# A 29,568-instruction two-block kernel: products of 512 columns, and the second mixer's projections issued inside its attention

## The chip, the cores and the metric

One core of a Trainium2 chip runs the kernel. The metric is the device time of one execution in microseconds (us), as the median of several runs. Engines: PE (TensorE), DVE (VectorE), ACT (ScalarE), POOL (GpSimd), SP (SyncE, which here only issues the weights' transfers).

## What is computed

The reference runs two models in a row on 256 tokens of 1024 features, everything in float32. Cut to what matters:

```python
# block 1: two layers, i = 0, 1
u = x @ w_in                                  # layer 0: conv_w_in; layer 1: moba_w_in (1024 x 2560)
y_mix = conformer_conv(u)                     # layer 0
y_mix = causal_attention(q, k, v)             # layer 1: 12 heads of 64, one block of 256 keys
y_mem = memory_attention(q_mem, mem_k, mem_v) # 4 heads of 64, 256 memory keys, both layers
y = concat([y_mix, y_mem]) @ w_o[i]
x = layer_norm(ALPHA * x + y)
x = layer_norm(ALPHA * x + mixture_of_experts(x))  # 32 experts, all of whose weights are read
# block 2: two layers
h = rmsnorm(x)
proj = h @ w_in                  # among it q, k, v of the differential attention, u and v of the gating unit
mixed = sum(sigmoid(h @ w_merge[n]) * (o_n @ w_branch[n]) for n in range(3))
x = x + mixed @ w_out
x = x + (silu(h @ w_ffn1) * (h @ w_ffn3)) @ w_ffn2
```

## The kernel before, in words

Each engine's program is written out by hand in order: `pe_all`, `act_all`, `dve_all`, `pool_all`, `sp_all` (L3165 to L3247) call one function per stage. An engine counts up a semaphore with each instruction, and others wait for that count (`wait_ge`), so an engine never passes an instruction that waits.

**Products in two halves.** A float32 operand is split into a rounded half (hi) and the rest (lo), and a product is made of three: hi x hi, lo x hi, hi x lo. Weights come by SP transfers in **units** of up to 128 x 4096 floats into a ring of four slots (`unit`, L245), and are cut into **pieces** of 2048 floats a partition (`cut`, `dense`, `wide`, L251 to L274). ACT rounds a piece in two halves (L427), DVE subtracts (L432). Only two pieces of halves exist at a time: a piece's split waits until PE has used the piece two before it. A slot is free again when its unit's last piece is split. `a_next(feed, i)` and `v_next(feed, i)` (L436 to L440) issue the splits up to piece i + 1 at the place where they are called.

**Two product helpers.** `p_feat` (L449) holds 128 columns of weights and streams 256 tokens. `p_toks` (L487) holds 128 tokens and streams a piece's 256 weight columns: eight row groups c, three products each (L498 to L500). A piece is either 8 row groups x 256 columns (cut by "n") or 4 row groups x 512 columns (cut by "a").

**Second mixer** (`pe_moba`, L1161, `act_moba`, `dve_moba`). x is transposed; then come 12 `p_feat` for q and k, 6 `p_toks` for v, 2 `p_feat` for the memory queries (pieces 0 to 9), and only then eight attention jobs of two heads each, in `p_attend` (L676): scores (L583, L585 for the mask), maximum on DVE (L596), exponential on ACT (L607), normalising on DVE (L628, L632), transposes on PE (L648), their copies on ACT (L659), values on PE (L669), and the result's two halves on DVE (L570, L572). The scores of job i + 2 are issued around the transposes of job i. Six jobs are causal, the last two read the memory. q is copied by ACT (L1196), k by DVE (L1222, L1223). **Out-projection** (`pe_out`, L1242; `dve_out`, L1306): eight groups of 256 columns in the order WO_ORDER, each added to x by DVE (L1315), with statistics; then the raw x is transposed (`pe_raw`) and the router's logits are computed (`pe_logits`).

**Expert stage.** 96 weight units of 2 MB stream through eight slots: the ring and four extra ones that overlay the mixer's memory. The first extra slot is loaded after the named product of `after` (L3230), the other three after the out-projection's last group; each further load waits for PE's products on the slot's previous unit. L1609 are the gate and up products, L1653 the down products.

**Block 2.** The differential attention (`pe_diff`, L2646) has the gating unit's projections as fill (`pe_sgu_in`, L2700): values of the attention `dv` (L2600) and of the gating unit `sv` (L2707) by `p_toks`, in two groups of 256 columns for each of two token tiles. The merge (`pe_merge`, L2867) ends in the out-projection `wout` in groups of 256 columns (L2890 to L2895); DVE adds them to x (L2983), takes statistics (L540) and makes the scale of the norm (L2077), with which PE folds x into the feed-forward's operand (L2086). The feed-forward (`pe_ffn`, L3022) runs `p_wide` (L462): one weight tile against both token halves at once, 512 columns (L470); its down products (L3042 to L3044) hold 128 tokens and stream 512 columns.

## Time and profile before

| | us |
|---|---|
| three runs, median (lowest to highest) | 2206.97 (2206.37 to 2208.34) |
| the profiled execution's own time | 2208.19 |
| its span, first to last instruction | 2206.3 |
| PE busy | 2084.1 (94%) |
| DVE busy | 1128.3 (51%) |
| ACT busy | 773.3 (35%) |
| POOL busy | 62.8 (3%) |
| DMA over the span | 600.25 MB, mean 272 GB/s |

Times in rows are from the span's start. A busy time of PE includes modelled ends of products, and successive products overlap: the distance of two starts, not the duration, is what a product costs. The granted clock is given as a share of 2.4 GHz. "ring<-in_w_up" is a transfer of expert weights into a ring slot; ps is any accumulator bank.

### The profile page before, as it was taken

To read this page: it belongs to the slowest core of one execution; us is meant where nothing else is said; L and a number is where in the kernel's file an instruction comes from. 1 tells how busy PE (TensorE), PEld (TensorE's weight loads), DVE (VectorE), ACT (ScalarE), POOL (GpSimd) and SP (SyncE) were. 2 spreads that over 40 slices of the span, in tenths; PEclk is the share of its full clock that TensorE was granted. 3 is DMA by queue.
4 is the path that set the end of the run, shared out by engine and by line. 5 is a ranking of instruction groups with operands and counts; after the bars stand their busy time and mean duration, and the time that the engine had idled before them with its cause. 6 is when DMAs were issued, how large, how long until landed. Compare 5 with 4: busy or idle time off the path is not lost.

```text
span 2206.3 us, 29568 instructions
## 1 busy us (share of the span) xinstructions
PE 2084.1 (94%) x12352; PEld 1470.8 (67%) x12352; DVE 1128.3 (51%) x1967; ACT 773.3 (35%) x1468; POOL 62.8 (3%) x96
## 2 busy tenths in 40 slices
PE   8989999999979899999999799999999999999998
PEld 7974433333358644333344588999888889999887
DVE  5964332222256543222222667567674676667665
ACT  4751111011035411101110355644654465544552
POOL 3000000000000000000000000011000000010000
PEclk9999999999989999999999899999999999999999
DMA  8628999999974389999999653454554724554552
GB/s 270 217 91 359 429 427 427 427 427 427 425 298 177 131 358 427 427 427 428 427 427 425 233 196 101 148 180 161 191 175 169 246 78 140 173 191 163 191 187 80
DMA packets 130251, 600.25 MB, mean 272 GB/s; under 512 B 6029, under 2 KB 26641, under 8 KB 103745
## 3 DMA queue, kind: packets, MB, share of 16 engines
q1 hardware_dynamic: 125808, 590.37, 67.8%
q10 hardware_dynamic: 3072, 6.74, 0.8%
q0 software_dynamic: 1232, 1.19, 0.4%
q8 instruction: 101, 1.65, 0.3%
q14 instruction: 38, 0.30, 0.0%
HBM read 597.22 MB, written 1.05 MB: 271 GB/s over the span
## 4 chain that ended last, share of the span: by engine, by line
PE 76%; DMA 16%; DVE 5%; ACT 2%; issue 1%; SPq 0%; DVEq 0%; ACTq 0%
PE ps L1609 12%; DMA ring<-in_w_up 10%; PE ps L470 7%; PE ps L1653 7%; PE ps L456 6%; PE ps L457 6%; PE ps L458 6%; DMA rx<-in_w_up 5%; PE ps L469 3%; PE ps L498 2%; PE ps L499 2%; PE ps L500 2%; PE ps L583 2%; PE ps L978 2%; PE ps L1538 1%; PE ps L3042 1%
## 5 line engine op out<-in xcount | busy, mean ns | idle before, releaser
L432 DVE TENSOR_TENSOR CL<-ring,CH 128x1024 fp32r<-128x1024 f32 x284 | 333.6, 1214 | 198.3 <-ACT CH L427 196.9
L1609 PE MATMUL ps<-ring,ARM 128*64 128x512 f32 x1024 | 352.4, 606 | 25.6 <-DMA ring<-in_w_up 19.7
L1609 PE MATMUL ps<-rx,ARM 128*64 128x512 f32 x1024 | 352.8, 606 | 22.5 <-DMA rx<-in_w_up 13.5
L427 ACT ACTIVATE CH<-ring 128x1024 fp32r<-128x1024 f32 x284 | 283.5, 1046 | 127.2 <-PE ps L3044 57.3
L1627 DVE TENSOR_TENSOR ARM<-ARM,ps 128x512 f32<-128x512 f32 x32 | 22.0, 688 | 438.8 <-PE ps L1609 438.8
L470 PE MATMUL ps<-XTHL,CH 128*128 128x512 f32 x704 | 240.6, 396 | 0.0
L1609 PEld LDWEIGHTS ps<-ring,ARM 128*64 128x64 f32 x1024 | 112.9, 139 | 181.4 <-issue 143.3
L1609 PEld LDWEIGHTS ps<-rx,ARM 128*64 128x64 f32 x1024 | 114.4, 139 | 174.3 <-issue 135.8
L456 PE MATMUL ps<-XTHL,CH 128*128 128x256 f32 x752 | 219.5, 292 | 0.0
L458 PE MATMUL ps<-XTHL,CL 128*128 128x256 f32 x752 | 212.7, 283 | 0.0
L457 PE MATMUL ps<-XTHL,CH 128*128 128x256 f32 x752 | 212.6, 283 | 0.0
L1682 ACT ACTIVATE YHe<-ps,ARM 128x512 fp32r<-128x512 f32 x64 | 44.0, 687 | 374.8 <-PE ps L1653 374.8
L1653 PE MATMUL ps<-ring,ARM 128*64 128x512 f32 x512 | 171.7, 599 | 1.6 <-DVE ARM L1432 1.6
L1653 PE MATMUL ps<-rx,ARM 128*64 128x512 f32 x512 | 172.1, 599 | 0.0
L469 PE MATMUL ps<-XTHL,CL 128*128 128x256 f32 x616 | 171.8, 279 | 0.0
L456 PEld LDWEIGHTS ps<-XTHL,CH 128*128 128x128 f32 x752 | 144.0, 192 | 3.5 <-issue 3.1
L457 PEld LDWEIGHTS ps<-XTHL,CH 128*128 128x128 f32 x752 | 144.1, 192 | 1.4 <-issue 1.0
L458 PEld LDWEIGHTS ps<-XTHL,CL 128*128 128x128 f32 x752 | 144.0, 192 | 0.0
L470 PEld LDWEIGHTS ps<-XTHL,CH 128*128 128x128 f32 x704 | 125.8, 188 | 23.8
L1695 DVE SCALAR_TENSOR_TENSOR YLe<-ps,ARM,YHe 128x512 fp32r<-128x512 f32 x64 | 48.0, 751 | 163.7 <-ACT YHe L1682 163.7
L469 PEld LDWEIGHTS ps<-XTHL,CL 128*128 128x128 f32 x616 | 116.1, 189 | 4.1
L1653 PEld LDWEIGHTS ps<-ring,ARM 128*64 128x64 f32 x512 | 51.8, 137 | 80.5 <-issue 78.4
(441 smaller groups left out, 3954.0 us busy)
## 6 DMA issues: line engine op xcount, KB each, us to landing
rx<-in_w_gate SPq DMA_DIRECT2D x34, 2048.0 KB, 24.7
ring<-in_w_up SPq DMA_DIRECT2D x32, 2048.0 KB, 26.2
ring<-in_w_gate SPq DMA_DIRECT2D x30, 2048.0 KB, 25.6
ring<-in_w_down SPq DMA_DIRECT2D x30, 2048.0 KB, 26.6
ring<-in_w_ffn SPq DMA_DIRECT2D x30, 2048.0 KB, 8.1
rx<-in_w_up SPq DMA_DIRECT2D x28, 2048.0 KB, 27.1
rx<-in_w_down SPq DMA_DIRECT2D x26, 2048.0 KB, 27.1
ring<-in_w_in SPq DMA_DIRECT2D x14, 2048.0 KB, 8.6
```

Source lines behind the costliest of these rows:

```text
L427: a.e.activation(pc.hi[:, cs], pc.ap[:, cs], ACT.Copy).then_inc(act_done, a.put("hi", pc.k, q))
L432: v.e.tensor_tensor(pc.lo[:, cs], pc.ap[:, cs], pc.hi[:, cs].bitcast(F), ALU.subtract).then_inc(dve_done, v.put("lo", pc.k, q))
L456: p.e.matmul(o, pc.hi[:, c, n0:n0 + 128], src[0][:, c, :], start=c == 0, stop=False)
L457: p.e.matmul(o, pc.hi[:, c, n0:n0 + 128], src[1][:, c, :], start=False, stop=False)
L458: m = p.e.matmul(o, pc.lo[:, c, n0:n0 + 128], src[0][:, c, :], start=False, stop=c == nk - 1)
L469: p.e.matmul(b[:, 0:256], pc.lo[:, c, n0:n0 + 128], XT[0][:, c, :], start=False, stop=False)
L470: m = p.e.matmul(b, pc.hi[:, c, n0:n0 + 128], XTHL[:, c, :], start=c == 0, stop=c == 7)
L498: p.e.matmul(o, xh, pc.hi[:, c, :], start=first and c == cs[0], stop=False)
L499: p.e.matmul(o, xl, pc.hi[:, c, :], start=False, stop=False)
L1609: i = p.e.matmul(b[64 * x:64 * x + 64, :], m.XG[:, c, s0 + 64 * x:s0 + 64 * x + 64], us[x].ap[:, c, :], start=c == 0, stop=c == 7)
L1653: i = p.e.matmul(b[64 * x:64 * x + 64, :], ht[:, c, 64 * x:64 * x + 64], us[x].ap[:, c, n * 512:n * 512 + 512], start=c == 0, stop=c == 3)
L1695: v.e.scalar_tensor_tensor(m.Y[1][:, k], tile("down", l, pair, n), weight(l, pair), m.Y[0][:, k].bitcast(F), ALU.mult, ALU.subtract).then_ ...
```

## The change

The weights of the second mixer are loaded in nine units instead of seven and reordered: memory queries first, then q, k, v of the last third of the heads, then q, k, v of the other two thirds. The memory jobs come first. Eight iterations each issue on PE one q and one k projection (the last two: the first half of the out-projection's row groups), the transposes of job i, the scores of job i + 2, in odd iterations two v groups, and the values of job i - 1. ACT and DVE are interleaved to match. The out-projection of the second mixer, `dv`, `sv` and `wout` use a new helper `p_rows`, which streams a piece of 4 row groups x 512 columns into a full bank of 512; DVE's additions, statistics and copies there are of 512 columns too. `sp_all` ties the first extra slot of layer 1 to ("v", 2, 1), the last v product, and the other three to ("wo1", 1, 1). Nothing in the diff touches the feed-forward.

The diff, cut to its core:

```diff
-                    wide(I["moba_w_in"][0], 0, 2560)
-                for n in range(0, 1024, 512):
-                    dense(rows(I["w_o"][l], n, n + 512), 8, 512)
+                    w = I["moba_w_in"][0]
+                    for n in (2304, 512, 1280, 2048):
+                        wide(w, n, n + 256)
+                    qkv = [unit(major(w, n, n + 512), 8, 512) for n in (0, 768, 1536)]
+                    for n in (0, 256):
+                        for u in qkv:
+                            cut(u, u.ap[:, :, n:n + 256])
+                if l == 0:
+                    for n in range(0, 1024, 512):
+                        dense(rows(I["w_o"][l], n, n + 512), 8, 512)
+                else:
+                    both = [unit(rows(I["w_o"][l], n, n + 512), 8, 512) for n in (0, 512)]
+                    for c in (4, 0):
+                        for u in both:
+                            cut(u, u.ap[:, c:c + 4, :])
...
-            for lo, hi in ((768, 1280), (1304, 2840), (3352, 3864), (2840, 3352)):
-                wide(w, lo, hi)
+            wide(w, 768, 1280)
+            wide(w, 1304, 2328)
+            for lo in (2328, 3352):
+                wide(w, lo, lo + 512, "a")
+            wide(w, 2840, 3352)
...
+        def p_rows(key, pc, t, src, c0, bank=None, ready=None, first=False, last=False, cs=range(4)):
+
+
+            o = take(key, bank) if first else tile(*key)
+            for c in cs:
+                xh, xl = (s[:, c0 + c, t * 128:t * 128 + 128] for s in src)
+                p_half(pc, c)
+                if ready:
+                    p.wait_ge(dve_done, v.at(*ready(c0 + c)))
                 p.e.matmul(o, xh, pc.hi[:, c, :], start=first and c == cs[0], stop=False)
...
+        moba_jobs = [Job(("mem", 1, j), QM[1][:, j, :], MK[:, j, :, :], False, buf1[j]) for j in range(2)]
+        moba_jobs += [Job(("moba", j), MQ[:, j, :], MKP[:, j, :, :], True, buf1[j % 2]) for j in range(6)]
...
-        chain(moba_jobs, [moba_value(j) for j in range(6)] + [mem_value(j) for j in range(2)], 4)
-        for j in range(8):
-            moba_jobs[j].part = j
+        chain(moba_jobs, [mem_value(j) for j in range(2)] + [moba_value(j) for j in range(6)])
+        for i, part in enumerate((6, 7, 4, 5, 0, 1, 2, 3)):
+            moba_jobs[i].part = part
+            moba_jobs[i].need, moba_jobs[i].need_a = (("k", i - 2), ("q", i - 2)) if i > 1 else (None, ("qm", i))
...
         def pe_moba():
...
+            def out(i):
+                if i > 1:
+                    p.wait_ge(dve_done, v.at("v", (i - 2) // 2, 0))
+                    p.wait_ge(act_done, a.at("v", (i - 2) // 2, 1))
+                j = jobs[i]
+                p_values(j, take(("out", j.tag), 5), True, True).then_inc(pe_done, p.put("out", j.tag))
+
             p_transposed("x1", X, x_ready)
             p.wait_ge(dve_done, v.at("x1", 1, 4))
-            for n in range(12):
-                if n % 2 == 0:
-                    pc = p_piece("mix1", n // 2)
-                p_feat(("qk", n), pc, (n % 2) * 128, MIX[1][1])
-            for k in range(3):
-                pc = p_piece("mix1", 6 + k)
-                for t in range(2):
-                    p_toks(("v", k, t), pc, t, MIX[1][1])
-            pc = p_piece("mix1", 9)
             for j in range(2):
-                p_feat(("qm", j), pc, j * 128, MIX[1][1])
-
+                p_feat(("qm", j), p_piece(f, 0), j * 128, x)
             p.wait_ge(act_done, a.at("mask"))
-            p.wait_ge(act_done, a.at("qm", 1))
-            p.wait_ge(dve_done, v.at("v", 2, 0))
-            p_attend(moba_jobs, p_head_out(1))
+            p_scores(jobs[0])
+            p_scores(jobs[1], (0,))
+            for i in range(8):
+                if i < 6:
+                    for n, q in enumerate("qk"):
+                        p_feat((q, i), p_piece(f, 1 + 3 * (i // 2) + n), (i % 2) * 128, x, bank=6 + n)
+                else:
+                    for t in range(2):
+                        pe_moba_out(i - 6, t, 4, (6 + t, 1 + t)[i - 6])
+                if i == 0:
+                    p_scores(jobs[1], (1,))
+                p_turned(jobs[i])
+                if i < 6:
+                    p_scores(jobs[i + 2])
+                    if i % 2:
+                        for t in range(2):
+                            p_toks(("v", i // 2, t), p_piece(f, 3 + 3 * (i // 2)), t, x, bank=6 + t)
+                if i:
+                    out(i - 1)
+            pe_moba_out(0, 0, 0, None, (0, 1))
+            out(7)
+
+        def pe_moba_out(n, t, c0, bank=None, cs=range(4)):
+            p_rows(("wo1", n, t), p_piece("mix1", W_O[1] + n + (0 if c0 else 2)), t, tuple(eights(x) for x in MIX[1][2]), c0, bank,
+                   lambda c: ("y1", c), first=c0 == 4, last=c0 == 0 and cs[-1] == 3, cs=cs)
...
+            a_next(f, 1)
+            a_exp(jobs[0])
+            for i in range(8):
+                if i:
+                    a_turned(jobs[i - 1])
+                if i < 7:
+                    a_exp(jobs[i + 1])
+                if i < 6:
+                    a.wait_ge(pe_done, p.at("q", i))
+                    a.e.activation(MQ[:, i, :], tile("q", i)[:, 0:256], ACT.Copy, scale=SCALE).then_inc(act_done, a.put("q", i))
+                    if i % 2:
+                        k = i // 2
+                        a_next(f, 2 + 3 * k)
+                        a_next(f, 3 + 3 * k)
+                        a_plain(MVV[:, 1, 256 * k:256 * k + 256], tile("v", k, 1)[:, 0:256], "v", k, 1)
+                        a_next(f, 4 + 3 * k)
+                else:
+                    a_next(f, 5 + i)
+            a_turned(jobs[7])
...
+            v_next(f, 1)
+            v_max(jobs[0])
+            v_max(jobs[1], (0,))
+            for i in range(8):
+                v_normed(jobs[i])
+                if i < 6:
+                    b = tile("k", i)
+                    v.wait_ge(pe_done, p.at("k", i))
                     v.wait_ge(pool_done, g.at("zero moba"))
-                    v.e.tensor_copy(MKP[0:64, n - 6, 0, :], b[0:64, 0:256])
-                    v.e.tensor_copy(MKP[64:128, n - 6, 1, :], b[64:128, 0:256]).then_inc(dve_done, v.put("qk", n))
-            for k in range(3):
-                v_next("mix1", 6 + k)
-                v.wait_ge(pe_done, p.at("v", k, 0))
-                v.e.tensor_copy(MVV[:, 0, 256 * k:256 * k + 256],
-                                tile("v", k, 0)[:, 0:256]).then_inc(dve_done, v.put("v", k, 0))
-            v_next("mix1", 9)
-            v_attend(moba_jobs, v_head_out(1))
+                    v.e.tensor_copy(MKP[0:64, i, 0, :], b[0:64, 0:256])
+                    v.e.tensor_copy(MKP[64:128, i, 1, :], b[64:128, 0:256]).then_inc(dve_done, v.put("k", i))
+                if i == 0:
+                    v_max(jobs[1], (1,))
+                k = i // 2
+                if i < 6 and i % 2:
+                    v_next(f, 2 + 3 * k)
+                if i < 6:
+                    v_max(jobs[i + 2])
+                    if i % 2:
+                        v_next(f, 3 + 3 * k)
+                        v_plain(MVV[:, 0, 256 * k:256 * k + 256], tile("v", k, 0)[:, 0:256], "v", k, 0)
+                        v_next(f, 4 + 3 * k)
+                else:
+                    v_next(f, 5 + i)
+                if i:
+                    v_head_out(1)(jobs[i - 1])
+            v_head_out(1)(jobs[7])
...
+            if l:
+                pe_moba_out(0, 0, 0, None, (2, 3))
+                pe_moba_out(1, 0, 0)
+                pe_moba_out(0, 1, 0)
+                pe_raw(l, 0)
+                pe_moba_out(1, 1, 0, None, (0, 1))
+                pe_logits(l, 0)
+                pe_moba_out(1, 1, 0, None, (2, 3))
...
+            if l:
+                for n, t in ((0, 0), (1, 0), (0, 1), (1, 1)):
+                    dve_added(l, n, t, 512)
...
-                p_toks(("dv", l, k, t), p_piece(f"in{l}", DIFF + 4 + k), t, XT, bank=B_FILL + t)
+                p_rows(("dv", l, t), p_piece(f"in{l}", DIFF + 4 + k), t, XT, 4 * k, B_FILL + t, first=k == 0,
+                       last=k == 1)
...
+            for n, t, c0 in WOUT_ORDER:
+                p_rows(("wout", l, n, t), p_piece(f, PIECE[6][2 * n + c0 // 4]), t, ms_, c0,
+                       ready=lambda c: (f"mixed{l}", c), first=c0 == 0, last=c0 == 4)
...
+        WOUT_ORDER = [(0, 0, 0), (0, 1, 0), (0, 0, 4), (0, 1, 4), (1, 0, 0), (1, 0, 4), (1, 1, 0), (1, 1, 4)]
...
+            v_next(f, PIECE[6][1])
+            for n in range(2):
+                for t in range(2):
+                    if (n, t) == (0, 1):
+                        v_next(f, PIECE[6][2])
+                    if (n, t) == (1, 1):
+                        v_next(f"ffn{l}", -1)
+                    xs = X[:, t, n * 512:n * 512 + 512]
+                    v.wait_ge(pe_done, p.at("wout", l, n, t))
+                    v.own()
+                    v.e.tensor_tensor(xs, xs, tile("wout", l, n, t), ALU.add).then_inc(dve_done, v.put("wout", l, n, t))
+                    v_stats("stats", t, n, 2, xs)
+                    if n:
+                        v_rms(f"merge norm{l}", t, 2)
+                        v_scale(f"merge norm{l}", t)
...
         def sp_all():
-            after = {(l, i): (f"wo{l}", 3, 1) if i else (("u", 11), ("qm", 1))[l] for l in range(2) for i in range(4)}
+            after = {(l, i): (("wo0", 3, 1), ("wo1", 1, 1))[l] if i else (("u", 11), ("v", 2, 1))[l] for l in range(2)
+                     for i in range(4)}
```

## Rows read from the trace of the kernel before

**Rows 1.** From the page: shares of the chain by engine; a product group of the feed-forward
```profile
PE 76%; DMA 16%; DVE 5%; ACT 2%; issue 1%; SPq 0%; DVEq 0%; ACTq 0%
...
L470 PE MATMUL ps<-XTHL,CH 128*128 128x512 f32 x704 | 240.6, 396 | 0.0
```

**Rows 2.** Stretches: length, busy PE, PEld, DVE, ACT, POOL; clock; DMA share, GB/s
```profile
701.72:738.54 36.82, 31.57 (x163) 18.43 (x161) 23.65 (x64) 25.91 (x86) 0.00 (x0) 0.91 0.42 172
...
782.74:1241.00 458.26, 426.17 (x1980) 178.72 (x1980) 129.94 (x199) 49.98 (x81) 0.00 (x0) 0.98 0.99 417
1245.00:1504.00 259.00, 255.90 (x2002) 239.39 (x2003) 172.67 (x320) 140.56 (x302) 14.81 (x22) 0.99 0.45 152
```

**Rows 3.** The chain that ended last: start, us, what
```profile
1180.96 26.36 DMA ring<-in_w_up
```

**Rows 4.** Timeline of SP's issues, 620 to 900 us
```profile
702.03 0.34 SPq L3243 DMA_DIRECT2D rx<-in_w_gate  x1
...
765.31 0.91 SPq L3243 DMA_DIRECT2D rx<-in_w_gate  x2
786.43 0.33 SPq L3243 DMA_DIRECT2D rx<-in_w_up  x1
```

**Rows 5.** Two source lines in a stretch: duration min/median/max, first and last start
```profile
L500 PE MATMUL ps<-CL,MXH x51: 278/283/283, 1513.1 to 1531.1; 128*128 128x256 f32 x51
...
L3044 PE MATMUL ps<-CL,FH x58: 389/389/389, 1671.2 to 1709.9; 128*128 128x512 f32 x58
```

**Rows 6.** Timeline of PE in the merge's out-projection
```profile
1512.45 0.28 PE L500 MATMUL ps<-CL,MXH 128*128 128x256 f32 x1
1512.77 0.39 PE L498 MATMUL ps<-CH,MXH 128*128 128x256 f32 x1
```

**Rows 7.** Durations on DVE and ACT: timelines, and one group of 701.72 to 738.54
```profile
627.56 0.69 DVE L540 BATCH_NORM_STATS2 SM<-X 128x6 f32<-128x512 f32 x1
...
667.48 0.42 DVE L1222 COPY ARm<-ps 64x256 f32<-64x256 f32 x1 [1.27 <-PE ps L458]
...
668.57 2.36 DVE L432 TENSOR_TENSOR WLm<-ring,WHm 128x1024 fp32r<-128x1024 f32 x2 [0.23 <-ACT WHm L427]
...
650.48 2.00 ACT L427 ACTIVATE WHm<-ring 128x1024 fp32r<-128x1024 f32 x2
...
L607 ACT ACTIVATE ARm<-ps,SM 128x256 f32<-128x256 f32 (+1 forms) x32 | 13.5, 444 | 0.5 <-DVE SM L596 0.4
...
1532.97 0.43 DVE L540 BATCH_NORM_STATS2 SM<-X 128x6 f32<-128x256 f32 x1
```

**Rows 8.** Timeline of PE in the attention of the second mixer
```profile
704.10 0.59 PE L583 MATMUL ps<-ARm 128*128 128x256 f32 x2
...
705.63 0.59 PE L583 MATMUL ps<-ARm 128*128 128x256 f32 x2
...
707.32 0.86 PE L648 MATMUL ps<-CST,ARm 128*128 128x128 f32 x3
...
709.87 0.89 PE L648 MATMUL ps<-CST,ARm 128*128 128x128 f32 x6
710.70 0.87 PE L669 MATMUL ps<-ARm 128*64 128x256 f32 x8
711.50 0.48 PE L583 MATMUL ps<-ARm 128*128 128x256 f32 x1
...
719.05 1.98 PE L583 MATMUL ps<-MK,ARm 128*128 128x512 f32 x4
...
735.09 3.63 PE L669 MATMUL ps<-ARm,MV 128*64 128x256 f32 x16
```

**Rows 9.** A wait of PE (timeline); two stretches with columns as in rows 2
```profile
728.68 0.45 PE L648 MATMUL ps<-CST,ARm 128*128 128x128 f32 x1 [2.01 <-DVE ARm L632]
...
728.40:731.80 3.40, 3.12 (x16) 2.35 (x16) 0.66 (x3) 1.19 (x2) 0.00 (x0) 0.51 0.01 2
...
735.20:738.60 3.40, 3.40 (x16) 1.62 (x16) 0.85 (x2) 3.37 (x6) 0.00 (x0) 0.50 0.02 5
```

More of the change, by code:

```diff
@@ L366, in program @@
             for n in range(0, 1024, 512):
-                dense(rows(I["w_out_2"][l], n, n + 512), 8, 512)
+                dense(rows(I["w_out_2"][l], n, n + 512), 8, 512, "a")
             begin(f"ffn{l}", CV)
@@ L497, in p_toks @@
                     between()
+                p.e.matmul(o, xh, pc.hi[:, c, :], start=first and c == cs[0], stop=False)
+                p.e.matmul(o, xl, pc.hi[:, c, :], start=False, stop=False)
+                m = p.e.matmul(o, xh, pc.lo[:, c, :], start=False, stop=last and c == cs[-1])
+            m.then_inc(pe_done, p.put(*key))
+            p.name("piece", pc.k)
+        def p_rows(key, pc, t, src, c0, bank=None, ready=None, first=False, last=False, cs=range(4)):
[5 more added lines that the diff above has]
+                    p.wait_ge(dve_done, v.at(*ready(c0 + c)))
                 p.e.matmul(o, xh, pc.hi[:, c, :], start=first and c == cs[0], stop=False)
@@ L1326, in dve_out, with dve_added, dve_variance @@
             v.name("end", "mix", l)
-        def dve_variance(l, t):
-            st = small("stats", 48).rearrange("p (t k s) -> p t k s", t=2, k=4)
+        def dve_added(l, n, t, w):
+            xs, parts = X[:, t, n * w:n * w + w], 1024 // w
+            v.wait_ge(pe_done, p.at(f"wo{l}", n, t))
+            v.own()
+            v.e.scalar_tensor_tensor(xs, xs, ALPHA, tile(f"wo{l}", n, t)[:, 0:w], ALU.mult,
+                                     ALU.add).then_inc(dve_done, v.put(f"wo{l}", n, t))
+            v_stats("stats", t, n, parts, xs)
+            if n == parts - 1:
+                dve_variance(l, t, parts)
+            if l and (n, t) == (0, 1):
+                dve_shift(l, 0)
+        def dve_variance(l, t, parts):
+            st = small("stats", 12 * parts).rearrange("p (t k s) -> p t k s", t=2, k=parts)
             mv, s = small(f"mv{t}", 2), small(f"sd{t}", 1)
```

149 lines of the change are left out of this document (49 added, 100 removed).

## The prediction

> **What bounds the kernel now.** The page first [rows 1]: the chain that ended last is 76% tensor engine (PE) and 16% DMA. So there are two regimes, and the table of stretches separates them [rows 2]. From 782.74 to 1241 us, the second expert stage, the DMA share is 0.99 at 417 GB/s: the weights' stream is the limit. From 1245 to 1504 us (most of block 2's first layer) PE is busy in 255.9 of 259 us, so the number of PE products and their spacing set the time. Between the two expert stages lies the second mixer, whose attention (701.72 to 738.54) has 5.3 us of idle PE and 0.91 of the clock.
>
> Does time won in the mixer survive a stage that DMA bounds? The stream's start decides. In the chain the wait for a transfer still stands at the stage's end (26.36 us from 1180.96) [rows 3]. The SP queue [rows 4] shows what lets the stream run: eight slots are filled ahead (the first issue at 702.03, the last two at 765.31, when the out-projection has ended), and the ninth load is issued only at 786.43, when the first expert's products release a slot. PE's first expert product is at 782.74, where the stretch begins. An expert stage that begins x us earlier therefore starts its steady stream x us earlier and ends x us earlier, if the eight slots are full by then.
>
> **What is in the change.** Its title speaks of three parts. The feed-forward with both halves as one operand is already in the kernel before: L470 runs 704 products of 512 columns [rows 1] and the diff touches nothing there. I price it at nothing, with no cover needed, as no instruction changes. Two parts remain.
>
> **Part 1: 512 columns instead of 256.** In the out-projection of the merge, 51 starts of L500 lie between 1513.1 and 1531.1 us, each one product in three: 18.0 / 150 = 0.120 us a product of 256 columns. For 512 columns with the same kind of operands (token tiles stationary, weights moving), L3044 has 58 starts from 1671.2 to 1709.9: 38.7 / 171 = 0.2263 us [rows 5]. Two narrow products against one wide: 0.240 - 0.2263 = 0.0137 us won per pair. Per layer of block 2 the values of the differential attention and of the gating unit have 96 products each and the out-projection 192: 384 become 192. Two layers: 384 pairs x 0.0137 = 5.3 us. The mixer's out-projection: 192 become 96, 1.3 us.
>
> What the row gives is 13.7 ns. A rule speaks against it: the Trainium skill, page "TensorE: Matmul & The Clock Gate", section "Back-to-back issue gap", states a warm gap of N/2.4 + 2.5 ns, which would save only 2.5 ns per pair, an estimate of 1.2 us for all 480 pairs instead of 6.6. The trace's 120 ns at 256 columns disagrees with its 109.
>
> Edges of this part. The merge's out-projection today stalls where it needs the last mixed halves of VectorE (DVE): the products of 1512.45 and 1512.77 are 0.32 apart instead of 0.12 [rows 6]; with three smaller such waits it is 0.5 us a layer. The new order has 24 wide products (5.4 us) before it needs the fifth row group, enough to pass these waits: 0.5 us won. At its end DVE adds and takes statistics over 512 columns instead of 256 (statistics 0.69 against 0.43 [rows 7], the add alike), so the last scale comes 0.5 us later. PE meanwhile folds the first tile; I put half of the 0.5 on the path, 0.3 lost. Net 0.2 a layer, 0.4 in all. The evacuations of dv and sv merge (two narrow into one wide, some 0.3 us more each time), wanted some 7 us later, behind the next fill's products; without that cover they would cost those 0.3 each. Part 1 in block 2: 5.3 + 0.4 = **5.7 us**.
>
> **Part 2: projections inside the attention.** The work does not shrink: still 480 products at 0.12, and eight jobs. What can go is PE's waiting. Pure PE time of a causal job: scores 704.10 to 705.63 = 1.53, transposes 709.87 to 710.70 = 0.83, values 710.70 to 711.50 = 0.80: 3.16 us [rows 8]. A memory job: scores 1.98 as busy time, 1.7 by starts; transposes eight against a causal job's six, 1.1; values 3.63 for two jobs at half clock, so 0.9 each: 3.7. Sum 6 x 3.16 + 2 x 3.7 = 26.4, against 36.8 taken. So **10.4 us** is wait and half clock: two waits of 2.0 us for normalising the last two jobs (one stands in [rows 9]), some 0.5 in each other job, and PE at 0.50 and 0.51 of its clock from 728.4 to 731.8 and from 735.2 to 738.6 [rows 9], with 6.5 us of busy PE. Before the first fall PE had waited for DVE. With projections between the steps PE stays dense, and I expect the higher level of the two (2.4 GHz) throughout.
>
> New waits. (a) First iteration: scores of job 2 need q0's copy, which ScalarE (ACT) does behind the exponentials of job 1, whose second half needs scores issued only after k0. From the end of the memory queries (649.9 by my count: 48 products from 642.4, the first third at half clock): scores of jobs 0 and 1 (2.6), q0 and k0 (5.8), second half (0.9), transposes (1.1) bring PE to 660.3. DVE copies k0 and takes the maximum until 660.2, ACT takes two exponentials (0.9) and the copy (0.4), so 661.8: 1.5 us. (b) Each later iteration: k's copy on DVE, two of 0.42 and the signals, 1.1 us after the last product [rows 7], against 0.83 of transposes: 0.2 x 5 = 1.0. (c) Job 7's transposed copy on ACT stands behind the split of piece 13 (2.0 us [rows 7]), which waits for piece 11's last product: 0.4. (d) The out-projection's fourth row group waits for job 7's two halves (0.4 each, as the copies of [rows 7]): 0.6. Together 3.5. Queued behind (a) on ACT is the split of the next piece, which has 8 us of cover.
>
> The busy sums have room. In two iterations PE has 17.3 of projection and 6.3 of attention. DVE has three splits of 2.36 (7.1), k copies (1.7) and some 6.6 of normalising, maxima, halves and v copy: 15.4. ACT has three splits of 2.0 (6.0), eight exponentials of 0.444 (3.6) and five copies (3.2): 12.8.
>
> Queues. SP issues nine mixer loads instead of seven (the same 14 MB), two issues of 0.4 us, long ahead. The first expert load now waits for the last v product, by my sum about 726 instead of 702; three go then, one near 736, one near 743, and the last three at the end of the out-projection, near 756.5, needing 15 us at 417 GB/s, so 772 before a start at 774.5. They are issued 17.4 us ahead of PE's start now (765.31) and as much then. POOL's clearing of the key area stays at the mixer's start, long before the first key copy.
>
> Part 2 with the mixer's narrow products: 10.4 + 1.3 - 3.5 = **8.2 us**. Bounds, as no row shows the interleaving: at best no new wait (11.7), at worst for the main case 3 us more of them (5.2); 8.2 is what the copies' own rows give.
>
> **Sum.** 8.2 + 5.7 = 13.9 us. The profiled execution took 2208.19 (span 2206.3, 1.9 around it), giving 2194.3. The shown median is 1.2 lower, 2206.97, so 2193.1. Against the runs 0.2% (4.4 us) is what a measurement can tell.
>
> **Rivals.**
> A. The interleaving wins nothing: new waits eat 10.4. Then 1.3 + 5.7 remain: 2200. For it: three engines in strict order, each with waits for the two others. Against: DVE and ACT are filled to 65% and 54% of PE's 23.6. 12%.
> B. Slower. In DVE's order the split of the next key piece stands ahead of the next job's normalising, and it waits for ACT, which waits for PE's v products. If each of eight iterations exposes a job's whole latency (first job: its scores are done by 704.10, its first transpose is at 707.32 [rows 8], 3.2 us), that is 8 x 3.2 = 25.6 us: 2206.97 + 25.6 - 10.4 - 1.3 - 5.7 = 2215.2. It decides from (10.4 + 1.3 + 5.7) / 8 = 2.2 us an iteration. Against: each iteration holds 5.8 us of projection, more than 3.2. 8%.
> C. The mixer ends earlier, but the stream does not start earlier, because three loads hang on the out-projection's end or the late first ones collide with the mixer's own: 8.2 lost, 2201.3. Rows 4 speak against it, the distance being the same. 8%.
> D. Wide products won't keep 0.2263 and save 2.5 ns a pair: then 6.6 shrinks to 1.2, 2198.5. L3044's row, a loop of this kernel, speaks against it. This is what the rule of the Trainium skill above would give. 6%.
> Main case, 2188 to 2199: 66%.
>
> **Numbers.** Range 2187 to 2203: it holds the main case, A, C and D; B is outside, and so is a gain of over 20. The low end is both best bounds (11.7 + 6.2 = 17.9, so 2189) and 2 us for clock stretches that fall elsewhere. Faster by over 0.2% (below 2202.6): main, D, and half of A and of C, since these lie within 3 us of the bound: 0.82. Same: their other halves, 0.10. Slower: 0.08.
>
> **What would show it.** Right: PE busy without the 2 us waits from the first mixer score to the out-projection; granted clock 1.00 there; the first expert product near 774.5; the stage's end, and block 2's start, 8 us earlier; 0.226 a product in the wide groups; block 2 shorter by 5.7. Wrong: a wait of over 1 us before each job's scores or transposes (A, B); expert products starting earlier but the chain's last DMA piece at the same time (C); wide starts 0.237 apart (D).

## The result and the profile after

Twelve runs of each kernel: 2200.92 us median after (2198.46 to 2204.27), 2206.14 before (2202.91 to 2208.34). The ratio is 0.9979, with a 95% interval of 0.9971 to 0.9986: 4.6 us faster (the medians are 5.2 apart), where 13.9 had been forecast. The profiled execution took 2200.75 us, with a span of 2198.7.

The table parts the span at five starts of PE that both kernels have: the mixer's first projection product (M), the first product of the router's logits for the second token tile (R), the first expert product (E), the first fold of block 2's layer 0 (F0) and of layer 1 (F1), and PE's last product (Z). Each entry is the difference of two starts in the timeline of the profiled execution.

| us | M to R, mixer | R to E, router | E to F0, experts | F0 to F1, layer 0 | F1 to Z, layer 1 |
|---|---|---|---|---|---|
| before | 125.04 | 15.31 | 464.36 | 476.52 | 475.10 |
| after | 119.84 | 16.26 | 462.64 | 475.82 | 474.38 |
| difference | -5.20 | +0.95 | -1.72 | -0.70 | -0.72 |

The mixer gave 5.2 us instead of 8.2, which is the lower of the two bounds given for the main case. The router took 1.0 of it back, and block 2 gave 1.4 instead of 5.7. The 1.7 of the expert stage are not the change's: two kernels with the old mixer, run below, needed 462.61 and 462.76 there, so the profiled execution of before was simply long in this stage.

Stretches of the kernel after, columns as in [rows 2]:

```profile
700.00:745.20 45.20, 43.51 (x297) 36.93 (x295) 27.69 (x49) 23.49 (x52) 0.00 (x0) 1.00 0.51 200
762.00:778.30 16.30, 11.40 (x64) 10.61 (x64) 12.19 (x47) 7.76 (x14) 0.00 (x0) 0.69 0.84 360
766.10:776.30 10.20, 7.71 (x35) 7.58 (x36) 7.53 (x30) 4.02 (x8) 0.00 (x0) 0.50 0.95 408
778.30:1236.00 457.70, 424.44 (x1980) 177.35 (x1980) 130.65 (x199) 49.98 (x81) 0.00 (x0) 0.98 0.99 417
1240.90:1499.80 258.90, 256.75 (x1920) 235.93 (x1921) 172.83 (x315) 141.25 (x298) 14.77 (x22) 0.99 0.45 155
```

The mixer's attention is now dense: in the first line PE is busy in 43.5 of 45.2 us at a clock of 1.00, where [rows 2] had 31.6 of 36.8 at 0.91, and the stretches at half the clock of [rows 9] are gone. That part of the forecast came in. The third line shows what came instead: 10.2 us at 0.50, which is 1.2 GHz, between router and experts, where before had 6.8.

The stream behaved as forecast too. SP's issues (timeline), and the chain's last transfer:

```profile
759.82 0.91 SPq L3324 DMA_DIRECT2D rx<-in_w_gate  x2
781.96 0.33 SPq L3324 DMA_DIRECT2D rx<-in_w_up  x1
```
```profile
1175.12 26.35 DMA ring<-in_w_up
```

Against [rows 4] the loads of the last two slots are issued 5.5 us earlier, the ninth load goes 4.5 us earlier, and the last transfer of the chain starts 5.8 us earlier than in [rows 3]. So time won in front of a stage that DMA bounds was kept.

Who held PE up in the mixer (waits of PE, 642 to 765 us of the kernel after: who waited, for whom, sum, times, longest; one of 1.7 us at the very start, which before has too, and two of the logits and the router at the end, 0.6 and 0.2, are left out):

```profile
PE ps L613 <- ACT ARm L1258: 1.4, 1, 1.4
PE ps L699 <- ACT SM L565: 1.3, 1, 1.3
PE ps L613 <- DVE ARm L1284: 1.2, 4, 0.3
PE ps L1350 <- DVE X L1407: 0.8, 1, 0.8
```

These are the prediction's new waits (a), (c) and (b), in this order, and the last addition. The view counts only idle time; by starts of products (the gap to the next start above the usual spacing) they cost more: (a) 1.57, (b) 0.28 once and 0.50 four times, (c) 1.46, (d) 0.26. Forecast were 1.5, 1.0, 0.4 and 0.6.

For (c) the profile names ScalarE. The timeline around it says something else:

```profile
742.18 2.36 DVE L447 TENSOR_TENSOR WLm<-ring,WHm 128x1024 fp32r<-128x1024 f32 x2 [2.77 <-ACT WHm L442]
...
744.45 0.42 DVE L600 CAST YHm<-ps 128x256 fp32r<-128x256 f32 x1
744.91 0.42 DVE L602 TENSOR_TENSOR YLm<-ps,YHm 128x256 fp32r<-128x256 f32 x1
...
745.38 0.63 PEld L699 LDWEIGHTS ps<-ARm 128*64 128x64 f32 x8 [1.72 <-DVE YLm L602]
745.39 0.87 PE L699 MATMUL ps<-ARm 128*64 128x256 f32 x8 [1.29 <-ACT SM L565]
```

Job 7's values (L699) go into the bank that still holds job 6's. DVE takes job 6's halves out of it (L600, L602) only after the split of the last weight piece (L447), and ends 0.06 us before PE begins. ScalarE's copy for job 7 had ended at 743.86. The weight load's row names DVE, the product's row ScalarE: a case in which the name on a wait has to be held against when that engine was done.

In block 2 one matmul per layer, the one that brings in row sums (L2394, L2307 before), waits longer. Before, then after (timelines):

```profile
1293.48 0.51 PE L2307 MATMUL ps<-UNSEEN,EYE 128*128 128x512 f32 x1 [0.61 <-ACT AB L2415]
```
```profile
1287.99 0.50 PE L2394 MATMUL ps<-UNSEEN,EYE 128*128 128x512 f32 x1 [1.28 <-ACT AB L2471]
...
1763.30 0.51 PE L2394 MATMUL ps<-UNSEEN,EYE 128*128 128x512 f32 x1 [1.01 <-ACT ring L2457]
```

In layer 1 there was no wait before. The diff touches neither the matmul nor its operands. What it touches is a counter. Most results get the next of eight banks by a counter that runs through the whole kernel, and a result may only be written when its bank's last holder has been read out. The change takes 26 such banks fewer in the mixer with its out-projection and 4 fewer in each out-projection of block 2, so everything behind it is dealt other banks.

The row sums themselves do not move: both kernels give them bank 4 (`take(("rows", l), 4)`). But the counter hands out bank 4 as well, and with the shift another result holds it last. In layer 0 that was `vc`, whose last copy out by ScalarE ended at 1293.42, 0.06 us before the row sums. Now it is `vals back`, which ScalarE copies later in its order (timelines of ACT, before, then after):

```profile
1291.53 1.89 ACT L2415 ACTIVATE AB<-ps 32x64 f32<-32x64 f32 x8
```
```profile
1287.55 0.38 ACT L2471 ACTIVATE AB<-ps 128x256 f32<-128x256 f32 x1
```

This copy ends at 1287.93, and the row sums start at 1287.99. In layer 1 the holder was the first group of keys, copied long before, and is now the second, whose copy ends 0.06 us before the row sums start.

### The profile page after: what moved, and what is told of

It reads as the page before. It is cut to its first block, busy times and chain, and to the rows that moved or that the text cites. A ratio compares the mean times of both kernels' runs of the same rounds, so it can differ in the third digit from the quotient of the medians.

```text
span 2198.7 us, 28566 instructions
## 1 busy us (share of the span) xinstructions
PE 2075.1 (94%) x11872; PEld 1439.8 (65%) x11872; DVE 1123.1 (51%) x1939; ACT 772.1 (35%) x1464; POOL 62.7 (3%) x96
## 3 DMA queue, kind: packets, MB, share of 16 engines
HBM read 597.22 MB, written 1.05 MB: 272 GB/s over the span
## 4 chain that ended last, share of the span: by engine, by line
PE 73%; DMA 17%; DVE 6%; ACT 3%; SPq 1%; issue 1%; DVEq 0%; ACTq 0%
PE ps L1696 12%; DMA ring<-in_w_up 10%; PE ps L485 7%; PE ps L1740 7%; PE ps L471 6%; PE ps L473 6%; PE ps L472 6%; DMA rx<-in_w_up 5%; PE ps L484 3%; PE ps L613 2%; PE ps L1008 2%; PE ps L1625 2%; PE ps L1626 1%; PE ps L3122 1%; PE ps L3124 1%; PE ps L3123 1%
## 5 line engine op out<-in xcount | busy, mean ns | idle before, releaser
L447 DVE TENSOR_TENSOR CL<-ring,CH 128x1024 fp32r<-128x1024 f32 x284 | 333.3, 1213 | 202.4 <-ACT CH L442 201.0
```

The source lines that it names most:

```text
L447: v.e.tensor_tensor(pc.lo[:, cs], pc.ap[:, cs], pc.hi[:, cs].bitcast(F), ALU.subtract).then_inc(dve_done, v.put("lo", pc.k, q))
```

## The experiments

Eleven kernels. Parts of them, as in the table above:

| us | M to R | R to E | E to F0 | F0 to F1 | F1 to Z | ratio to before |
|---|---|---|---|---|---|---|
| e1 block 2 only | 125.16 | 15.33 | 462.61 | 474.55 | 473.14 | 0.9974 (0.9964 to 0.9985) |
| e2 mixer only | 119.77 | 16.22 | 462.30 | 477.85 | 475.10 | 0.9985 (0.9976 to 0.9994) |
| e3 banks | 120.12 | 14.93 | 462.21 | 474.53 | 473.14 | 0.9953 (0.9941 to 0.9965) |
| e4 job 6 first | 119.69 | 15.35 | 462.47 | 475.90 | 474.44 | 0.9971 (0.9960 to 0.9982) |
| e5 q0 first | 118.15 | 15.45 | 462.52 | 475.83 | 474.39 | 0.9966 (0.9953 to 0.9979) |
| e6 k parted | 117.94 | 15.38 | 462.42 | 475.80 | 476.06 | 0.9970 (0.9960 to 0.9981) |
| e7 filler | 119.67 | 14.33 | 463.35 | 477.51 | 476.07 | 0.9978 (0.9969 to 0.9987) |
| e8 all five | 117.47 | 15.83 | 462.80 | 474.57 | 473.13 | 0.9953 (0.9940 to 0.9967) |
| e9 before, other banks | 125.32 | 15.42 | 462.76 | 477.82 | 476.40 | 1.0015 (1.0004 to 1.0025) |
| e10 copies | 115.89 | 15.39 | 462.69 | 474.49 | 473.06 | 0.9939 (0.9924 to 0.9954) |
| e11 copies, filler | 115.55 | 15.14 | 464.78 | 474.53 | 473.12 | 0.9939 (0.9924 to 0.9954) |

The stages of one order of work repeat within 0.1 us in block 2 and 0.4 in the mixer. The mixer's scatter is the half clock at its beginning: it lasts 4.0 to 5.7 us past the first product (before 4.04, after 4.48, e6 3.96, e8 5.01, e10 5.36). With half of that time taken off M to R, the kernels with the old mixer (before, e1, e9) have 123.02, 123.03 and 123.02, and those with the unedited new one (after, e2, e3, e7) 117.56 to 117.61, so that on this count the change won 5.4 there. The ratios alone, with intervals some 0.25% wide, could not part effects of 1 to 2 us.

### e1: the wide products of block 2 alone

The kernel before with the diff's parts in block 2, and nothing in the mixer.

> The kernel before with the wide products of block 2 alone (attention values, gating values and out-projection in 512 columns; mixer as before). My theory: the wide products pay less than 5.7 us here, because in the traces of before and after block 2 became only 1.4 us shorter, 1.9 to 2.0 of the rest being lost where the matmul of row sums finds its bank later free. With the mixer as before the banks handed out ahead of layer 0 do not shift, so layer 0 should be shorter than before by about 1.5 to 2 us (its rows wait at 0.8 as before), while layer 1, whose banks do shift by four through the wide out-projection of layer 0, keeps part of its loss. Expected: block 2 shorter by 2.5 to 3.5 us, time 0.1 to 0.2% under before. Rival (the prediction's own term): 5.7 us less, 2201 against 2207. Rival D (wide products save 2.5 ns a pair): about 1 us less.

Block 2 became 3.93 us shorter (1.97 and 1.96), above what my theory gave and below the prediction's 5.7. The shift by four that layer 1 gets here does no harm, which I had expected it to do. By parts of a layer, against before: up to the row sums nothing, the values (row sums to merge) -1.05, the out-projection (merge to folding) -1.17 and in layer 1 -1.22, the rest +0.26 and +0.30. Rival D is out: 2.5 ns a pair would be 1.0.

### e2: the mixer alone

The kernel before with the mixer's hunks, its out-projection wide, and block 2 with 256 columns.

> The kernel before with the mixer's part alone (projections inside the attention, its out-projection wide; block 2 with 256 columns). My theory: the last product of the mixer's out-projection ends 5.4 us earlier than before counted from the moment its input is ready, the first expert product 4.3 us, as in the changed kernel; block 2 then loses 1 to 2 us of it at the matmul of row sums if the bank rotation is what costs there (28 banks fewer taken in the mixer by the rotation give a shift of two modulo eight). Time 3 to 4 us under before. Rival (the prediction): 8.2 us less. Rival: the mixer wins nothing and the whole gain is block 2's: same as before.

As the theory said: the mixer 5.3 us shorter, the router 0.9 longer, and layer 0 of block 2, whose code is that of before, 1.33 longer through the banks alone. Layer 1 is as before to 0.01. (The mixer takes 26 banks fewer, not 28; that is the shift of two.) The two parts alone come to 0.9974 and 0.9985, together to 0.9959, and the whole change to 0.9979: the difference has the sign of the bank cost, though the intervals overlap.

### e3: the banks put back

```diff
 def pe_nsa(l):
     n, f = nsas[l], f"in{l}"
+    spun[0] += (2, 4)[l]
```

> The changed kernel with the counter that hands out the eight banks moved on by 2 ahead of layer 0 and by 4 ahead of layer 1 of block 2, so that the matmul of row sums and its neighbours get banks whose holder is evacuated early, as before. Theory (the bank costs the time): the waits ahead of the row sums fall from 1.5 and 1.2 us back to 0.8 and under 0.2, block 2 becomes 1.9 us shorter, time about 0.1% under the changed kernel, 2199. Rival (the waits come from the row sums' operands, or from PE arriving there earlier): they stay at 1.5 and 1.2 us and the time stays.

```profile
1287.94 0.51 PE L2395 MATMUL ps<-UNSEEN,EYE 128*128 128x512 f32 x1 [0.61 <-ACT AB L2503]
...
1761.42 0.49 PE L2395 MATMUL ps<-UNSEEN,EYE 128*128 128x512 f32 x1
```

Both waits are back to what before had (timeline of this kernel), and the two layers became 1.29 and 1.24 us shorter, 2.53 in all, to within 0.02 of e1. That is 0.6 more than the row sums' waits: layer 0 of the changed kernel also had a gap of 0.75 us ahead of the first product of a projection, at 1392.66, where e3 has 0.10. It comes and goes with the banks: e2 and e9, which have before's code there, have it too. By ratios 0.9953 against 0.9979.

### e4: job 6's halves ahead of the last split

```diff
-                else:
+                elif i < 7:
                     v_next(f, 5 + i)
                 if i:
                     v_head_out(1)(jobs[i - 1])
+                if i == 7:
+                    v_next(f, 5 + i)
```

> The changed kernel with one order changed on VectorE: in the last iteration it takes the halves of job 6 ahead of the split of weight piece 13, not behind it. Theory (job 7's values wait for the bank that job 6's halves still hold): the wait of 1.46 us ahead of job 7's values falls to under 0.4, the last product of the mixer's out-projection comes 1.0 to 1.4 us earlier, time 1 us less. Rival (the profile's own releaser, ScalarE's transposed copy of job 7 behind its split): the wait stays at 1.4 to 1.5 us, since ScalarE's order is the same.

The wait ahead of job 7's values went altogether, though ScalarE's order is the same: the rival, and with it the profile's name for the releaser, is out. But another one grew. From the timeline of this kernel, the out-projection's fourth row group, which needs job 7's halves:

```profile
749.42 0.42 DVE L602 TENSOR_TENSOR YLm<-ps,YHm 128x256 fp32r<-128x256 f32 x1
...
749.90 0.50 PE L528 MATMUL ps<-WHm,YHm 128*128 128x512 f32 x1 [0.76 <-DVE YLm L602]
```

By starts (c) and (d) fell from 1.46 + 0.26 to 0 + 0.93, a gain of 0.8. The stage table shows only 0.15, because in this execution the half clock of the mixer's beginning lasted 5.7 us past the first product instead of 4.5 (it ended at 650.7, after 645.0). From the scores of job 2 on (661.55 and 664.89) to R it is 100.45 against 99.77: 0.7 won, less than the 1.0 to 1.4 expected.

### e5: q0's copy ahead of job 1's exponentials

```diff
-                if i < 7:
+                if 0 < i < 7:
                     a_exp(jobs[i + 1])
                 if i < 6:
                     a.wait_ge(pe_done, p.at("q", i))
...
+                    if i == 0:
+                        a_exp(jobs[1])
```

> The changed kernel with one order changed on ScalarE: in the first iteration of the mixer's attention q0's copy goes ahead of job 1's exponentials instead of behind them. Theory (the scores of job 2 wait for a copy that stands behind exponentials whose scores come last): the wait of 1.57 us ahead of the scores of job 2 falls to 0.3 to 0.5 (what is left is the copy of k0 on VectorE), the first expert product comes 1.1 to 1.3 us earlier counted from the first mixer product. Rival: VectorE's copies of k0, which end late as well, then set the wait, and it stays above 1.2 us.

The whole wait (a) is gone, and the mixer is 1.69 us shorter. The prediction's 1.5 for (a), and its reason, hold.

### e6: k's copy on two engines

```diff
...
+                    a.e.activation(MKP[64:128, i, 1, :], tile("k", i)[64:128, 0:256], ACT.Copy).then_inc(act_done, a.put("k", i))
...
-                    v.e.tensor_copy(MKP[0:64, i, 0, :], b[0:64, 0:256])
-                    v.e.tensor_copy(MKP[64:128, i, 1, :], b[64:128, 0:256]).then_inc(dve_done, v.put("k", i))
+                    v.e.tensor_copy(MKP[0:64, i, 0, :], b[0:64, 0:256]).then_inc(dve_done, v.put("k", i))
```

> The changed kernel with k's copy of each iteration parted: ScalarE copies the upper 64 partitions, VectorE only the lower 64, instead of VectorE both, one after the other. Theory (from the second iteration on the scores of the next job wait for the second of two copies of 0.42 us on VectorE): the four waits of 0.50 us and the one of 0.28 us ahead of the scores fall to 0.1 or less, together 1.5 to 2.0 us. Rival: ScalarE, which has its splits and exponentials to do, reaches its half later than VectorE did both, and waits come up elsewhere in the iterations; then the mixer gains nothing or loses.

The part left out of the diff lets the scores wait for ScalarE's copy of k instead of that of q, which it now does first. All waits of (b) are gone and the mixer is 1.90 us shorter, although (a) grew from 1.57 to 1.94 (ScalarE's half of k0 stands behind the exponentials as well). Some 0.3 of the 1.90 is a shorter half clock at the beginning; from the scores of job 2 to R, which leaves out both, it is 98.41 against 100.45, 2.0 won. So (b) cost 2.3 by its gaps, of which this edit gives 2.0 back, not 1.0: each of two copies of 0.42 in a row on DVE, plus signals, came 0.5 us after PE's transposes had run out, not 0.2.

Layer 1 of block 2 is 1.68 us longer here than in the changed kernel, with the same code. In that layer PE ran at half the clock for 3.4 us from 1762.1; see e7.

### e7: products in the router's idle time

```diff
             b = take(("places", l))
+            for _ in range(14 if l else 0):
+                p.e.matmul(b[:, 0:128], C("ones"), C("before"), start=True, stop=True)
             p.wait_ge(dve_done, v.at("sel", l))
```

> The changed kernel with 14 products of 128 columns in the router of block 1's second layer, whose results are overwritten, issued where PE otherwise sits idle for 4.0 us until VectorE has chosen the experts. Theory (the stretch at half the clock from 766.1 to 776.3 us comes behind PE's idle time in the router, and costs 1 to 3 us between the router and the first expert product, which is where 1.1 us of the mixer's gain went): the granted clock stays at 1.00 there or the half stretch is shorter, and the first expert product comes 1 to 3 us earlier counted from the last product of the mixer. Rival (VectorE and ScalarE set the pace between router and experts, the clock doesn't matter): under 0.5 us. Rival: the products overshoot the idle time and delay the router.

Two stretches of this kernel, router to experts and one in block 2 (columns as in [rows 2]), and the row sums ahead of the second one (timeline):

```profile
770.00:777.00 7.00, 5.35 (x40) 4.62 (x42) 5.79 (x19) 2.62 (x5) 0.00 (x0) 1.00 0.84 360
1288.30:1291.70 3.40, 3.40 (x13) 2.70 (x12) 0.43 (x1) 0.40 (x3) 0.00 (x0) 0.51 0.00 0
```
```profile
1286.84 0.51 PE L2396 MATMUL ps<-UNSEEN,EYE 128*128 128x512 f32 x1 [1.29 <-ACT AB L2473]
```

The clock stays at 1.00 up to the experts, and R to E falls by 1.93, as the theory had it. But the time did not follow: 0.9978 against 0.9979. The expert stage took 0.7 longer, and in block 2 both layers were 1.69 longer. The second line shows where: 3.4 us at half the clock, beginning 1.5 us after PE took up work again, having waited 1.3 us for the row sums' bank; the same stands in layer 1 at 1766.2, 2.3 us after.

Over all profiles, 13 such long waits of the row sums (1.2 to 1.6 us by starts) were followed by a half stretch three times: both layers here, layer 1 in e6. Of the 13 other row sums (0.9 us or less by starts, seven of them without any wait) none was. Three against none can be chance, so a cost of the bank shift beyond the 2.5 us is possible, not shown. The Trainium skill, page "TensorE: Matmul & The Clock Gate", section "A second HAM failure mode: psum-queue depth-cycling", tells of a kernel whose PE idles briefly between groups of products while it cycles through banks, and whose clock keeps falling for it. The three of the 13 long waits here agree with it in kind, with 3.4 us at half the clock each; the other ten do not.

### e8: all five edits together

> The changed kernel with all five edits (bank counter, halves of job 6 ahead of piece 13, q0's copy first, k's copy parted, the 14 products in the router's idle time). Theory, as a sum: 2.5 us of banks (as measured alone in block 2: 950.2 to 947.7 us), 0.7 of the halves, 1.2 of q0's copy, 1.8 of the k copies, 1 to 2 of the clock: 7 to 8 us under the changed kernel, 2193 to 2194, which is where the prediction had put the change itself. Rival: the waits of the mixer stand in a row on three engines, so one taken away lets the next one show, and less than half of their 3.7 us comes through: 2196 to 2197.

0.9953: 10.4 us under before and 5.7 under the changed kernel by the ratios (2195.43 us median beside 2205.88), short of the 7 to 8. The banks gave 2.5 as booked, but the router stage only 0.4, not 1 to 2, and the mixer is 2.4 shorter (2.6 without the longer half clock at its beginning), not 3.7. The waits view of PE shows why:

```profile
PE ps L613 <- ACT ARm L1266: 1.5, 1, 1.5
```

Wait (a) is still there. With q0 first, the exponentials of job 1 stand behind q0, and ScalarE's half of k0 behind these: the one edit moves the exponentials to just where the other edit's copy has to wait for them. e10 mends that.

### e9: the kernel before with the changed kernel's banks

```diff
 def pe_nsa(l):
     n, f = nsas[l], f"in{l}"
+    spun[0] += (6, 4)[l]
```

> The kernel before, with nothing of the change, but with its bank counter moved on by 6 ahead of layer 0 and by 4 ahead of layer 1 of block 2, so that the row sums get the banks that the changed kernel gives them. Theory (the shift of the banks alone costs what block 2 lacks in the changed kernel): the waits ahead of the row sums rise from 0.8 and under 0.2 to 1.5 and 1.2 us, block 2 (951.6 us from its first fold to its last product) becomes 2 to 2.5 us longer, and in some executions a stretch of 3.4 us at half the clock follows one of these waits, as in three of twelve such waits in the profiles so far (none behind the short waits), which costs 1.65 us more. Time 2 to 3 us above before. Rival (banks matter only together with the wide products): as before within 0.5 us.

(The waits counted there as twelve were eleven. And the shift gives the row sums no other bank; it gives their bank 4 the last holder that it has in the changed kernel.)

```profile
1292.37 0.50 PE L2308 MATMUL ps<-UNSEEN,EYE 128*128 128x512 f32 x1 [1.29 <-ACT AB L2385]
...
1769.71 0.50 PE L2308 MATMUL ps<-UNSEEN,EYE 128*128 128x512 f32 x1 [1.02 <-ACT ring L2371]
```

Same waits as in the changed kernel (timeline), with nothing of the change in it. Layers 0 and 1 are 1.30 us longer each, 2.6 together; the median is 2209.06 beside 2206.75, ratio 1.0015 (1.0004 to 1.0025). No half stretch fell there in the profiled execution. The shift of the counter alone costs what block 2 lacks.

### e10: the first iteration's copies both ahead of the exponentials

This kernel is e8 without the 14 products, and in ScalarE's first iteration q0's copy, its half of k0, then job 1's exponentials.

> The changed kernel with the bank counter set as in the first rotation run, the halves of job 6 first, k's copy parted, and in the first iteration both q0's copy and ScalarE's part of k0 ahead of job 1's exponentials. Theory (in the run with all five edits the first iteration still waited 1.67 us because ScalarE's part of k0 stood behind those exponentials): that wait falls to 0.3 or less, so the mixer comes to its end 1.4 us earlier than in the run with all five edits (115.6 us from the first mixer product to the last addition's transposes, now 114.3), 3.7 us earlier than in the changed kernel. Time 2.5 + 3.7, some 6 us, under the changed kernel: 2194 to 2195. Rival: a wait of over 1 us stays there, behind VectorE.

The two longest waits of PE in the mixer of this kernel behind its first product (642 to 765 us):

```profile
PE ps L1357 <- DVE X L1414: 0.8, 1, 0.8
PE ps L528 <- DVE YLm L602: 0.8, 1, 0.8
```

No wait before scores or values is left. From the first product to the last addition's transposes it is 114.10 us (114.3 expected; 118.04 in the changed kernel); up to R the mixer is 3.95 us shorter than in the changed kernel, 9.15 shorter than before. The time is 2193.74 us median (2191.50 to 2195.93) beside 2206.75, ratio 0.9939: 13.5 us under before, and the version that beats both kernels.

### e11: the same with the 14 products

> The kernel of the run before with the 14 products in the router's idle time. Theory (the half clock between router and experts costs 1 to 2 us, as the filler's own profile showed: 14.3 instead of 16.3 us from the logits' product to the first expert product): 1 us less than without them, 2193 to 2194. Rival (the stream that bounds the expert stage does not start earlier with the experts): the first expert product comes earlier, but block 2 does not.

The picture is the rival's: the first expert product comes 0.6 us earlier, counted from M, but the expert stage takes 2.1 longer, and the ratio is the same, 0.9939. Since that stage scatters by nearly as much in kernels that do not differ in the work ahead of it (464.36 in before, 462.61 in e1), the profile does not show that the stream's start is the reason. A half stretch of 3.4 us remained at 767.3 even with the products. The filler is not worth having on what these runs show.

## Why the prediction was off

The direction was right, and both parts won time in the way described, but the gain was 4.6 to 5.2 us instead of 13.9. That the measured 2200.92 lies in the range is luck: it is outside the main case's 2188 to 2199, in the room that had been left for A and C, and neither of them occurred. Four terms of the sum failed: the bank counter, put at nothing (2.5 us); the new waits, sized too small (2.1); the edges and the values of part 1 (1.8); and the router, put at nothing (1.0). By the prediction's own steps:

**The price of wide products** held. In the changed kernel's merge, one source line in a stretch, as [rows 5]:

```profile
L530 PE MATMUL ps<-CL,MXH x20: 389/389/398, 1511.3 to 1524.2; 128*128 128x512 f32 x20
```

(1524.2 - 1511.3) / (19 x 3) = 0.2263 us a product, the forecast price; narrow it is 0.120. So 256 columns more cost 0.106, and beyond its 512 columns at 2.4 GHz (0.2133) a product costs 13 ns, which a pair saves once. The Trainium skill, page "TensorE: Matmul & The Clock Gate", section "Back-to-back issue gap", gives the gap of an isolated product as its columns at 2.4 GHz plus 2.5 ns. The slope agrees with these starts, the constant does not. In the values, where fills and copies interleave, e1 gave 1.05 us for 96 pairs, 11 ns each: 0.3 a layer less than forecast.

**The edges of part 1** were mis-sized. The 0.5 us a layer at the mixed halves was booked as won in full. e1's out-projection gained 1.2 us, less than its 96 pairs at 0.0137 (1.3) alone, since wide products use up a weight piece's first half as one and reach its second half before DVE has split it (timeline of the changed kernel):

```profile
1507.34 0.39 PE L530 MATMUL ps<-CL,MXH 128*128 128x512 f32 x1
1507.94 0.50 PE L528 MATMUL ps<-CH,MXH 128*128 128x512 f32 x1 [0.22 <-DVE CL L447]
```

0.60 between two starts instead of 0.23, and 0.34 to the next one: together 0.5, as much as the waits of before that were to be won. The new order traded one stall for another of the same size. The loss of 0.3 at the scale was right (0.26 and 0.30). Together part 1 is worth 3.9, not 5.7.

**What was not in the sum** was the bank counter. The step that failed here is the check of what else the edit moves: it listed queues, buffers and engines, but not the one piece of state that the edit moves for everything behind it. Through it other results hold bank 4 ahead of the row sums, and are read out late. It costs 2.5 us (e3), 2.6 in e9: the largest single miss, and the reason why block 2 shows 1.4 instead of 3.9.

**The mixer's new waits.** (a) 1.5 forecast, 1.6 measured (e5: 1.7 back). (b) 1.0 forecast, 2.3 measured by its gaps, 2.0 by what e6 gave back; the step took two copies of 0.42 against 0.83 of transposes, and the delay came out at 0.5 instead of 0.2. (c) and (d) 1.0 forecast, 1.7 measured, and (c) had the wrong cause: not ScalarE's copy but the bank that DVE empties behind a split (e4). That is 5.6 of waits instead of 3.5, 2.1 of the 3.0 missing. Another 0.2 went to the last addition, now over 512 columns (last product to R 2.98 us, before 2.79). Another 0.2 is the half clock at the mixer's beginning, 4.48 us past the first product instead of 4.04. The remaining 0.5 no run here assigns to a step.

**The router** was priced at nothing. It took 0.95 more in the profile: 10.2 us at half the clock instead of 6.8. e2 had 10.2 again and needed 16.22. But e3, with the same mixer and router, had 6.8 us of it and needed 14.93, and e4 to e6 had 6.8 and needed 15.4, so this is an execution's luck with the clock as much as the change's cost. The half stretch itself comes, with either length, in all kernels in which PE idles 4 us for the choice of experts; the 14 products removed it in e7 and left 3.4 us of it in e8 and e11.

**The stream** was right: C is out, as its earlier loads show. D is out by the starts above. A's time, 2200, is nearest to the result, but not its reason: the mixer gained 5.2 us, more than the 1.3 that A leaves it. B did not occur.

The sum, in the prediction's order: 5.2 (mixer) - 1.0 (router, this execution) + 3.9 (wide products) - 2.5 (banks) = 5.6, beside 4.6 by the ratio and 5.2 by the medians; the half stretches behind the long waits, which the profiled execution did not have, may lower it in others.

## What to carry to other kernels

Where results get their buffers from a counter that runs through the kernel, an edit that takes fewer of them changes every bank behind it: price that. A fixed bank alone does not protect a result: the row sums had one, but the counter dealt it to others too. The counter has to skip it, or be set so that the holder just ahead is read out early. When three engines hand work around in one iteration, write down for each copy what stands ahead of it on its engine: in e10 the mixer became 3.95 us shorter by reordering copies (with one of them shared between two engines), with no arithmetic left out. And compare stage by stage between shared events; that told 0.1 us in block 2, while the totals of single executions differed by 2 us in a stage that nobody had touched.

## What had not been expected of the hardware

A wait of PE of only 1.0 to 1.3 us ahead of the row sums, amid otherwise dense products, was in 3 of 13 cases followed, 1.5 to 2.3 us after PE's return, by 3.4 us at 1.2 GHz, and cost 1.7 us beyond itself; the 13 row sums with a wait of 0.6 us or none had no such stretch. But shorter waits are not safe for that: early in the expert stage PE waits 0.86 and then 0.78 us for DVE, 1.5 us apart (in before's execution until 797.55 and 799.08). In 4 of the 13 executions 3.4 us at half the clock begin within a microsecond of the second (before's at 800.0).

The stage that DMA bounds (0.99 busy at 417 GB/s) took 462.2 to 462.8 us in ten of the thirteen profiled executions and 463.35, 464.36 and 464.78 in the others, in which the number of products and bytes in the stage is the same. These three are among the four executions with the early half stretch just named; the fourth, e3's, took 462.21, so the stretch alone does not explain it, and the cause stays open.
